# Sharing the moves of left-over blocks between VectorE and ScalarE, and a later place for the gelu

## What was changed

In the down groups, VectorE makes the second half of the moves (`place_rest`), right behind its transpose, and ScalarE only the first; the groups that make gate and up keep all sixteen moves on ScalarE. In all groups that have a gelu, ScalarE's gelu stands behind the high half of unit 2 and no longer behind that of unit 1.

```diff
@@ ScalarE, ffn: the groups of gate and up
                         for j in range(8):
                             split(Unit(u0 + AHEAD + 8 + j, i, 8))
-                            if j == 1:
+                            if j == 2:
                                 ffn_gelu(i + g)
-                            if j == 2:
                                 ffn_upper(i + g, i * 2)
                             if j in (4, 5):
                                 place_left(i + (group + 1), j - 4)
@@ ScalarE, ffn: the down groups
                     for j in range(2 * quads):
                         split(Unit(down_u + AHEAD + j))
-                        if j == 1:
+                        if j == 2:
                             ffn_gelu(g + k // 2 - 1)
-                        if j == 2:
                             ffn_upper(g + k // 2 - 1, k - 2)
-                        if j in (quads, quads + 1):
-                            place_left(group, j - quads)
+                        if j == quads:
+                            place_left(group, 0)
                     if quads == 4:
...
-                                if j in (4, 5):
-                                    place_left(i + (group + 1), j - 4)
+                                if j == 4:
+                                    place_left(i + (group + 1), 0)
                     else:
...
-                                if j in (quads, quads + 1):
-                                    place_left(group + m, j - quads)
+                                if j == quads:
+                                    place_left(group + m, 0)
@@ VectorE
+            def place_rest(group):
+
+                dve.wait_ge(left_turned, group + 1)
+                for tokens in (2, 3):
+                    for feats in range(4):
+                        last = V.tensor_copy(left_t_blocks[feats * 32:(feats + 1) * 32, :, tokens, :],
+                                             left_blocks[tokens * 32:(tokens + 1) * 32, :, feats, :])
+                last.then_inc(left_placed, 1)
@@ VectorE, ffn: the down groups
                         if j == 2 * quads - 3:
                             turn_left(group)
+                            place_rest(group)
...
                                 if j == 5:
                                     turn_left(i + (group + 1))
+                                    place_rest(i + (group + 1))
...
                                 if j == 2 * quads - 3:
                                     turn_left(group + m)
+                                    place_rest(group + m)
```

## What the kernel has to compute

```python
D_MODEL, D_FF = 2048, 5632

def conv_ffn(h, buf, w_up, w_gate, conv_w, conv_b, w_down):
    up = h @ w_up
    gate = h @ w_gate
    ext = jnp.concatenate([buf.astype(gate.dtype), gate], 1)
    act = jax.nn.gelu(causal_dwconv(ext, conv_w, L) + conv_b)
    return (act * up) @ w_down, ext[:, -(FFN_CONV - 1):]

# in each layer, behind the mixer:
x = x + y
y, fb = conv_ffn(rms_norm(x, p['norm_ffn'][l]), ...)
x = x + y
```

## Baseline

| | |
|---|---|
| time, median of 3 runs | 2813.75 us |
| profiled execution, its own time | 2817.45 us |
| its span in the profile | 2815.6 us |
| TensorE matmuls busy | 2783.5 us (99%) |
| TensorE weight loads busy | 2543.8 us (90%) |
| VectorE busy | 1783.7 us (63%) |
| ScalarE busy | 1398.4 us (50%) |
| GpSimd busy | 138.2 us (5%) |
| the moves of left-over blocks (L1021) | 1088 instructions, 335.2 us busy, 308 ns each |

### Profiler output for the unedited kernel

How to read it: one execution, slowest core, us unless ns; L and a number is a source line. 1 busy time by engine, 2 the same in 40 slices (tenths; PEclk the granted TensorE clock), 3 DMA queues, 4 the chain that set the end, 5 groups by cost and what they waited for, 6 DMA issues and landing times.

```text
span 2815.6 us, 45170 instructions
## 1 busy us (share of the span) xinstructions
PE 2783.5 (99%) x15887; PEld 2543.8 (90%) x15887; DVE 1783.7 (63%) x2583; ACT 1398.4 (50%) x2249; POOL 138.2 (5%) x136
## 2 busy tenths in 40 slices
PE   9999999999999999999999999999999999999997
PEld 8999999888888888888899999998888888888886
DVE  7666645676466755676866666447674567646665
ACT  5343334665445454545544443446655454545554
POOL 0000021000000000002200000220000000000013
PEclk9999999999999999999999999999999999999999
DMA  6444344454444444444444444444444444454442
GB/s 238 139 146 145 125 150 146 143 164 136 163 149 150 148 157 156 142 159 141 143 146 149 139 144 142 148 141 149 156 148 151 156 142 164 136 170 142 156 145 105
DMA packets 120782, 420.17 MB, mean 149 GB/s; under 512 B 13688, under 2 KB 19840, under 8 KB 120576
## 3 DMA queue, kind: packets, MB, share of 16 engines
q1 hardware_dynamic: 120128, 418.45, 45.3%
q10 hardware_dynamic: 576, 0.66, 0.1%
HBM read 412.92 MB, written 6.14 MB: 149 GB/s over the span
## 4 chain that ended last, share of the span: by engine, by line
PE 95%; ACT 2%; DVE 2%; issue 1%; DMA 0%; POOL 0%; ACTq 0%; DVEq 0%; POOLq 0%
PE gb L528 32%; PE gb L488 29%; PE gb L538 21%; PE ab L498 9%; PE ab L563 3%; ACT work L1021 2%; PE ab L576 1%; ACT w_hi L876 1%; DVE work L1242 0%; DVE x L1255 0%; DMA x<-in_x 0%; DVE x L1248 0%; PE ab L754 0%; DVE x L1257 0%; DVE work L1944 0%
## 5 line engine op out<-in xcount | busy, mean ns | idle before, releaser
L1218 DVE TENSOR_TENSOR w_lo<-raw,w_hi 128x1024 fp32r<-128x1024 f32 x767 | 945.8, 1244 | 710.6 <-ACT w_hi L876 707.4
L876 ACT ACTIVATE w_hi<-raw 128x1024 fp32r<-128x1024 f32 x769 | 811.5, 1058 | 1012.3 <-PE gb L488 452.1
L528 PE MATMUL gb<-a,w_hi 128*128 128x512 f32 x2816 | 684.5, 390 | 0.0
L488 PE MATMUL gb<-a,w_hi 128*128 128x320 f32 x2800 | 625.3, 312 | 2.1 <-DVE x L1257 1.5
L528 PEld LDWEIGHTS gb<-a,w_hi 128*128 128x128 f32 x2816 | 525.1, 188 | 106.3
L488 PEld LDWEIGHTS gb<-a,w_hi 128*128 128x128 f32 x2800 | 467.5, 188 | 5.0 <-issue 2.1
L488 PE MATMUL gb<-a,w_lo 128*128 128x320 f32 x1400 | 432.9, 309 | 0.0
L1021 ACT ACTIVATE work<-work 32x128 f32<-32x128 f32 x1088 | 335.2, 308 | 186.1 <-DVE work L1242 173.2
L538 PE MATMUL gb<-a,w_lo 128*128 128x320 f32 x2816 | 426.9, 309 | 0.0
L538 PEld LDWEIGHTS gb<-a,w_lo 128*128 128x128 f32 x2816 | 419.8, 188 | 6.9
L528 PE MATMUL gb<-b,w_hi 128*128 128x512 f32 x1408 | 344.1, 392 | 6.6 <-DVE x L1257 6.6
(11 more groups left out here) (199 smaller groups left out, 1664.2 us busy)
## 6 DMA issues: line engine op xcount, KB each, us to landing
raw<-in_weights SPq DMA_DIRECT2D x769, 512.0 KB, 3.4
out_y<-work SPq DMA_DIRECT2D x4, 640.0 KB, 3.0
out_c<-work SPq DMA_DIRECT2D x8, 257.0 KB, 4.8
x<-in_x SPq DMA_DIRECT2D x3, 640.0 KB, 7.2
work<-m_scratch SPq DMA_DIRECT2D x8, 192.0 KB, 4.8
work<-in_ret_tables SPq DMA_DIRECT2D x8, 160.0 KB, 3.2
work<-in_ml_state SPq DMA_DIRECT2D x8, 128.5 KB, 4.3
work<-in_w_pool SPq DMA_DIRECT2D x1, 1024.0 KB, 8.1
```

The costliest lines, as they stand in the source:

```text
L488: last = nc.tensor.matmul(bank(b, m), w[:, at:at + P], v, start=kg == k == n == 0, stop=kg == groups - 1 and k == UK - 1 and n == 2)
L528: last = nc.tensor.matmul(gb[:, 2 * p + m, :], w_hi[:, at:at + P], act[:, t:t + 512], start=q == k == 0, stop=final and low_first and k == ...
L876: nc.scalar.activation(w_hi[:, at:at + UW], raw[:, at:at + UW], ACT.Copy).then_inc(hi_ready, 1)
L1218: V.tensor_tensor(w_lo[:, at:at + UW], raw[:, at:at + UW], w_hi[:, at:at + UW].bitcast(F32), ALU.subtract).then_inc(lo_ready, 1)
```

## Measured

The kernel now needs 0.68% less time.

The changed kernel takes 2794.92 us (median of 4 runs, 2792.08 to 2795.21) against 2813.88 us before, run beside it: 0.9932 of the time before, with a 95% interval of 0.9915 to 0.9949, or 19.0 us less. Its profiled execution took 2794.66 us.

A forecast was written before the change was run, and what follows sets the result against it. The prediction took TensorE, busy for 99% of the span, to bound the kernel. Its terms, 5.7 + 11.2 + 1.5 + 1.8 + 1.0 = 21.2 us saved, gave 2793 us, with a range of 2788 to 2801 us.

The forecast's parts named there:

- That TensorE bounds the kernel, and only its waits can be won: Whole kernel: TensorE is busy for 99% of the span, so only its few waits can be won back.
- The gelu's term: Groups with a gelu: moving it behind the next weight half removes that half's wait, 38 times 0.15 us, 5.7 us.
- The twelve-tile groups: Down groups of twelve-tile blocks: sharing the moves removes about 4.0 us twice and 0.8 us in four later groups, 11.2 us.
- The wait of 1.5 us at the first FFN's end: End of the first FFN: this wait goes as well, 1.5 us.
- A shorter wait for the final sum of squares: Final sum of squares: about 1.8 us of its wait goes.
- Small waits at the start of groups: Start of groups: about 1 us of small waits goes.
- That the kernel would get slower if a move took VectorE about 1 us: Eight such 32-partition moves ahead of VectorE's split would hold the additions longer than ScalarE did, for some 2825 us.

## Looking back

### Why the prediction was right, and the term that was too large

It forecast 2793 us, and 2794.92 us was measured. Most of the gain came from the blocks of twelve feature tiles in the two FFNs, where the moves of left-over blocks held back an addition that TensorE waited for: the six down groups there that are followed by another down group became 11.6 us shorter, of 136.1. With the shared moves alone the kernel took 2799.35 us, 14.8 us less than before; with the later gelu alone it took 2808.77 us, 5.4 us less.

- **That TensorE bounds the kernel, and only its waits can be won**: right. In the sixteen-tile blocks VectorE took over half of the moves too, and stretches in which TensorE had not waited kept their 13.78 us from one run of 32 low-weight matmuls to the next.
- **The gelu's term, 38 waits of 0.15 us, 5.7 us**: right. A high half of the weights had stood behind ScalarE's wait of 2.37 us for the convolution. The gelu starts as early within its group as before, and nothing behind it moved. The trace has 0.16 us for each, 6.1 us in the FFNs with the later gelu alone, and 5.4 us in the medians.
- **The twelve-tile groups, 4.0 us twice and 0.8 us four times, 11.2 us**: right; 4.2 us twice and 0.8 us four times. Eight moves took VectorE 1.85 us (2.3 us were allowed for), beside ScalarE's 2.56 us, and the blocks are added 3.0 us behind the first move instead of 6.2. Of the 4.2 us about 2.5 are the pause itself (TensorE's matmuls behind the addition start 0.93 us after the left-over matmuls in front of them, and had started 3.39 us after) and the rest is a slower clock behind it: the granted clock was 0.57 in the four microseconds after the pause and is 1.00 now; the forecast had put the two at 2.3 and 1.6 us. A kernel in which ScalarE made all sixteen moves, in one go and with no weight half between them, won 4.3 us in these groups in each FFN. So most of it is how early the addition comes, and not which engine moves. It won less than sharing the moves did (5.8 us in each FFN), as its first group took 22.40 us and not 20.89, with a wait of 1.06 us for a high half that the sixteen moves delayed.
- **The wait of 1.5 us at the first FFN's end would go**: this term was too large; 1.0 us went. The addition now stands behind TensorE's own last low-weight matmuls, so 0.5 us of it stays with TensorE, however early the blocks are in place.
- **A shorter wait for the final sum of squares, 1.8 us**: right; TensorE's wait for it fell by 1.7 us, from 4.3 to 2.6 us. The matmuls behind it ran at a granted clock of 0.54 (0.59 before), and the end of the kernel became 1.4 us shorter in this trace. With the shared moves alone the wait was the same 2.6 us, the clock was 1.00, and the end was 3.05 us shorter. Which of the two is usual for the changed kernel is not shown.
- **Small waits at the start of groups, 1 us**: right; 1.1 us with the shared moves alone, in the first down groups of the four sixteen-tile blocks (0.26 to 0.30 us each).
- **That the kernel would get slower if a move took VectorE about 1 us**: a move took 220 ns, so this did not come about; what it would have cost no run shows.

In the two traces the terms came to 6.0, 11.6, 1.0, 1.4 and 1.1 us, 21.1 us in all against the 21.2 us of the forecast: the sum came so close in part by luck, as terms that were too large and too small cancelled. The medians differ by 19.0 us. The profiled execution before had been 3.6 us slower than its median, that after 0.3 us faster. Of the 22.7 us between their spans 2.0 lie ahead of the first FFN, where the change does nothing: its first matmul starts at 446.83 us before and at 444.80 us now, and other kernels with the same code there had either time. Executions that were only timed leave no trace, so where the rest of the difference lies stays open.

### What to carry to other kernels

Where one engine is 99% busy, count the stretches that repeat and compare each with the shortest of its kind: the 0.16 us by which one stretch in two was longer, and the 4 us by which one group stood out, were most of the gain. In a list that an engine works through in order, a wait belongs behind whatever is ready sooner; moving the gelu by one place cost no instruction. Before splitting work over two engines, look for what is queued in front of the result: all sixteen moves in one go won 4.3 us in each FFN's twelve-tile groups, and lost 4.7 us in the stages ahead of them, nearly all of it in four groups where the addition stood behind a weight half that they delayed.

### What the runs showed of the hardware

- Behind a pause of TensorE of 2.3 us, matmuls of 512 columns came to start 427 ns apart instead of 227, at a granted clock of 0.57 over four microseconds; the pause thus cost 4.2 us and not 2.5. The clock fell behind all four pauses for the addition in the twelve-tile blocks (two in the kernel before, two with the later gelu alone, 2.29 to 2.31 us each; 0.57 to 0.67 over the four microseconds behind).
- Behind a pause of 1.06 us for a weight half, near the same place, the granted clock stayed at 1.00 and eight matmuls took 2.11 us.
- The length of a pause alone does not tell: at the end of the kernel a pause of 2.56 us was followed by a granted clock of 0.54 in the changed kernel, and by 1.00 with the shared moves alone.
- A move of 32 partitions by 128 elements in float32 took VectorE 220 ns and ScalarE 308 ns.
- The busy time of TensorE fell by 13.9 us with the same matmuls. The slow matmuls behind a pause count as busy, and so do most of the 38 short waits for a high half: they show as 11.5 us of idle time of the weight loads, and as 0.4 us of the matmuls.
